# The first block's attention with scores, bias and exponential three units ahead, over four banks and four rows

**Trace summary.** One profiled execution on the slowest core, in us unless ns is written; L12 is line 12 of the kernel. 1 busy time (PEld: TensorE's weight loads), 2 busy tenths in 40 slices (PEclk: granted clock), 3 DMA queues, 4 the chain that ended last, 5 costly groups with the idle time before them and its releaser, 6 DMA issues. The chain is left out here.

```text
span 4320.5 us, 52368 instructions
## 1 busy us (share of the span) xinstructions
PE 3914.2 (91%) x19042; PEld 3185.2 (74%) x19042; DVE 2263.0 (52%) x4038; ACT 1536.5 (36%) x2638; POOL 125.4 (3%) x188
## 2 busy tenths in 40 slices
PE   5999978999899997899969998699999679898999
PEld 3887766888688776688848887588888457576887
DVE  3665564666566566366643345245555444444555
ACT  2222453222322335322245555232221454543222
POOL 1000000000100000000000000000000000000000
PEclk9999989999999998999989999899999889998999
DMA  6443202443544320244311110112121100002332
GB/s 242 134 136 102 64 25 73 137 131 117 179 131 136 98 66 23 78 137 131 112 52 49 54 40 16 54 54 63 58 63 34 55 29 1 25 1 78 95 96 77
DMA packets 98987, 350.86 MB, mean 81 GB/s; under 512 B 11043, under 2 KB 14627, under 8 KB 97912
## 3 DMA queue, kind: packets, MB, share of 16 engines
q1 hardware_dynamic: 75768, 271.50, 20.4%
q0 software_dynamic: 18304, 70.33, 5.0%
q10 hardware_dynamic: 4736, 6.62, 0.4%
HBM read 342.59 MB, written 11.06 MB: 82 GB/s over the span
## 5 line engine op out<-in xcount | busy, mean ns | idle before, releaser
L174 DVE TENSOR_TENSOR w_lo<-w_raw,w_hi 128x1024 fp32r<-128x1024 f32 x494 | 607.0, 1230 | 1165.6 <-ACT w_hi L167 1165.2
L167 ACT ACTIVATE w_hi<-w_raw 128x1024 fp32r<-128x1024 f32 x494 | 523.0, 1060 | 1867.1 <-PE ps L198 1699.1
L196 PE MATMUL ps<-h_hi,w_hi 128*128 128x512 f32 (+1 forms) x2824 | 1094.1, 387 | 66.6 <-DVE h_lo L255 35.0
L197 PE MATMUL ps<-h_lo,w_hi 128*128 128x512 f32 (+1 forms) x2824 | 1082.3, 383 | 0.0
L198 PE MATMUL ps<-h_hi,w_lo 128*128 128x512 f32 (+1 forms) x2824 | 1081.5, 383 | 0.0
L196 PEld LDWEIGHTS ps<-h_hi,w_hi 128*128 128x128 f32 x2824 | 537.2, 190 | 194.0 <-issue 54.9
L198 PEld LDWEIGHTS ps<-h_hi,w_lo 128*128 128x128 f32 x2824 | 537.2, 190 | 103.2
L197 PEld LDWEIGHTS ps<-h_lo,w_hi 128*128 128x128 f32 x2824 | 538.6, 191 | 100.1 <-issue 1.4
L196 PE MATMUL ps<-a_hi,w_hi 128*128 128x512 f32 x1472 | 548.8, 373 | 3.3 <-DVE ctx_x L454 3.3
L197 PE MATMUL ps<-a_lo,w_hi 128*128 128x512 f32 x1472 | 547.0, 372 | 0.0
L198 PE MATMUL ps<-a_hi,w_lo 128*128 128x512 f32 x1472 | 545.9, 371 | 0.0
(11 more groups left out here) (253 smaller groups left out, 4500.6 us busy)
## 6 DMA issues: line engine op xcount, KB each, us to landing
w_raw<-in_w_first SPq DMA_DIRECT2D x316, 512.0 KB, 3.6
w_raw<-in_w_mlp SPq DMA_DIRECT2D x128, 512.0 KB, 3.6
shared<-in_w_ada POOLq DMA_DIRECT2D x96, 512.0 KB, 4.3
w_raw<-in_w_even SPq DMA_DIRECT2D x26, 512.0 KB, 3.7
w_raw<-in_w_odd SPq DMA_DIRECT2D x24, 512.0 KB, 3.7
near_stage<-near_bias POOLq DMA_DIRECT2D x32, 256.0 KB, 2.9
bias_rows<-bias_line SPq DMA_DIRECT2D x1, 5120.0 KB
shared<-silu_cond POOLq DMA_DIRECT2D x4, 1024.0 KB, 5.0
```

Source lines behind the costliest of these rows:

```text
L167: act.activation(self.hi[:, n % H, :], self.raw[:, n % R, :], ACT.Copy).then_inc(self.hi_done, 1)
L174: dve.tensor_tensor(self.lo[:, n % self.n_hl, :], self.raw[:, n % self.n_raw, :], self.hi[:, n % self.n_hl, :].bitcast(F32), ALU.subtract) ...
L196: pe.matmul(out, lhs[0], rhs[0], start=start, stop=False)
L197: pe.matmul(out, lhs[0], rhs[1], start=False, stop=False)
```

**Old kernel.**

| | before |
|---|---|
| device time, median of 3 | 4327.04 us (4322.94 to 4331.87) |
| profiled execution | 4322.1 us |
| its span | 4320.5 us |
| PE busy | 3914.2 us (91%) |
| DVE busy | 2263.0 us (52%) |
| ACT busy | 1536.5 us (36%) |
| granted TensorE clock, mean | 0.955 |
| PE, DVE, ACT busy in 634 to 646 us | 12.00, 7.24, 9.57 us |
| exponentials of the first block | 578.5 to 1751.5 us, 128 of them |

**Reference program.**

```python
scores = (q @ k.T) * scale + bias          # 128 queries x 128 to 512 keys; masked keys get -1e30
m = max(scores, sink)                      # the sink in eight of the heads
p = exp(scores - m)
o = (p @ v) / (p.sum(-1) + exp(sink - m))
```

**Patch.** A new argument `ahead` says how many units the scores, the bias and the exponential run in front of the transposes. It is 3 in the first block and stays 2 elsewhere. With 3, the scores of a unit go to one PSUM bank out of four (before: to one of two pairs of banks), and the biased scores to one of four SBUF rows (before: two). The rows added are a new tensor, `deep_scores`. The widening of the queries keeps its place, `widen(u + 4)`.

```diff
-            def __init__(self, S, tmp, units, groups, turns, q_wide=None):
+            def __init__(self, S, tmp, units, groups, turns, q_wide=None, ahead=2):
+                self.ahead, self.banks, self.rows = ahead, 4 if ahead > 2 else 2, len(tmp["s"])
...
             def scores_ps(self, u, a, b):
+                if self.banks == 4:
+                    return ps[:, u % 4, a:b]
                 return ps[:, 2 * (u % 2):2 * (u % 2) + 2, :].rearrange("p a n -> p (a n)")[:, a:b]
+            def row(self, u, a, b):
+                return self.tmp["s"][u % self.rows][:, a:b]
...
# TensorE, score(u)
                     if self.q_wide is not None:
                         pe.wait_ge(self.q_ready, u + 1)
                         q = self.q_wide[:, u % 4, :]
-                    if u >= 2:
-                        pe.wait_ge(self.biased, u - 1)
+                    if u >= self.banks:
+                        pe.wait_ge(self.biased, u - self.banks + 1)
...
-                score(0)
-                score(1)
+                for u in range(self.ahead):
+                    score(u)
                 for u in range(len(units) + 1):
                     if u < len(units):
                         turn_probabilities(u)
-                        score(u + 2)
+                        score(u + self.ahead)
...
# ScalarE
-                exp(0)
-                exp(1)
+                for u in range(self.ahead):
+                    exp(u)
                 for u in range(len(units) + 1):
                     for t in self.range_of(u) if u < len(units) else ():
                         if t % 2 == 0:
                             self.copy_pt(act, lambda o, i: act.activation(o, i, ACT.Copy), t, self.by_act)
-                    exp(u + 2)
+                    exp(u + self.ahead)
                     widen(u + 4)
...
# VectorE, bias(u)
-                    if u >= 2:
-                        dve.wait_ge(self.turned, self.t_end[u - 2])
+                    if u >= self.rows:
+                        dve.wait_ge(self.turned, self.t_end[u - self.rows])
...
-                    bias(u + 2)
+                    bias(u + self.ahead)
...
-            at = attention_temps(ctx, scratch[:, 0:2, :], scratch[:, 2:4, :])
+            deep = sb(ctx, "deep_scores", [128, 2, 512])
+            at = attention_temps(ctx, [scratch[:, 0, :], scratch[:, 1, :], deep[:, 0, :], deep[:, 1, :]],
+                                 scratch[:, 2:4, :])
...
-            att = Attention(S, at, units, groups, turns, q_wide)
+            att = Attention(S, at, units, groups, turns, q_wide, 3)
```

More of the change, by code:

```diff
@@ L612, in turn_probabilities @@
                             m = pe.transpose(ps[:, 4 + t % 2, 128 * j:128 * j + 128],
-                                             tmp["s"][:, u % 2, 128 * (b + j):128 * (b + j) + 128], ident[:, :])
+                                             self.row(u, 128 * (b + j), 128 * (b + j) + 128), ident[:, :])
                         m.then_inc(self.turned, 1)
@@ L661, in exp @@
                         act.wait_ge(self.out_done, u // 8 - 1)
-                    act.activation(tmp["s"][:, u % 2, 0:n], tmp["s"][:, u % 2, 0:n], ACT.Exp,
+                    act.activation(self.row(u, 0, n), self.row(u, 0, n), ACT.Exp,
                                    bias=tmp["nm"][:, u % 16:u % 16 + 1], scale=-1.0,
@@ L720, in bias @@
                         m = dve.tensor_tensor_reduce(
-                            tmp["s"][:, u % 2, at:at + n], self.scores_ps(u, col, col + n), b, 1.0,
+                            self.row(u, at, at + n), self.scores_ps(u, col, col + n), b, 1.0,
                             unit["init"] if k == 0 else tmp["part"][:, (u + k + 1) % 2:(u + k + 1) % 2 + 1],
@@ L758, in vector @@
                     dve.memset(self.q_wide[:, :, :], 0.0).then_inc(self.q_zero, 1)
-                bias(0)
-                bias(1)
+                for u in range(self.ahead):
+                    bias(u)
                 for u in range(len(units) + 1):
@@ L1717, in even_layer @@
                 w["sin"] = stage[:, 0, :]
-                at = attention_temps(ctx, carve(0, [2, N2]), carve(2 * N2, [2, N2]))
+                at = attention_temps(ctx, [carve(0, [N2]), carve(N2, [N2])], carve(2 * N2, [2, N2]))
                 O, q_wide = carve(4 * N2, [2, 512]), carve(4 * N2 + 1024, [4, 128])
```

**Outcome.** Slower: a run takes 3.5% more time than it did.

| | before | after |
|---|---|---|
| device time, median (4 runs each) | 4325.62 us (4322.94 to 4331.87) | 4475.98 us (4471.74 to 4481.75) |
| profiled execution / its span | 4322.1 / 4320.5 us | 4473.89 / 4472.3 us |
| granted TensorE clock, mean | 0.955 | 0.928 |

The ratio is 1.0346, with a 95% interval of 1.0328 to 1.0364: the change costs about 150 us. The head of the profile's page shows nearly the same number of instructions (52368 before) and the same work for VectorE and ScalarE; only TensorE is busy for longer (3914.2 us before).

A forecast was written before the change was run, and what follows sets the result against it. The prediction took a one-unit loop, held by ScalarE's queue order, to pace the first block's attention: 4327 + 106 (loop, both layers) + 30 (TensorE clock) = 4463 us, range 4415 to 4515.

The forecast's parts named there:

- clock term: First block's attention: TensorE, idle over a third of its time, may lose full clock in part of the stretch; 30 us more.
- The main cause: First block's attention: score, bias, exponential, widening and next score form a loop over one unit, with nothing in it overlapping.
- The size of the ring: First block's attention: 2.14 us per unit against 1.31 before; 64 x 0.83 = 53 us per layer, 106 in both.
- the mean of all 64: First block's attention: units have 128 to 512 keys, 272 on average, so the 256-key unit is taken as mean.
- What the lead should save: First block's attention: TensorE's waits for exponentials, 5.2 us per layer, about 10 us in two layers, removable by more lead.
- VectorE's waits: First block's attention: the bias waits for its scores in the same loop turn as before, so these waits stay.
- Banks and rows: First block's attention: they do not help against the one-unit loop, since ScalarE's queue holds the order.
- The other side: First block's attention: widenings come early enough, only exponential waits vanish, 4317 us; chance of faster by over 0.2%: 0.03.

**Why the prediction was right, with its clock term too small.**

The forecast was 4463 us, 4415 to 4515; measured were 4475.98 us, against 4325.62 before.

**The main cause.** ScalarE widens the query of unit u+4 right behind the exponential in its program. The change moved that exponential from unit u+2 to u+3 and left the widening. So a score had to wait for the exponential of the unit just before it, and score, bias, exponential and widening became a ring over a single unit, in which nothing overlaps. Two runs show it: the kernel before, with its queries widened three units ahead in place of four and nothing else touched, took 4472.26 us; the changed kernel with the widening put ahead of the exponential took 4323.13 us, as fast as before (ratio 0.9992, 0.9982 to 1.0002).

**The size of the ring** was forecast as 2.14 us a unit of 256 keys against a pace of 1.31, 106 us in both layers. The trace after has turns of 2.12 and 2.25 us (scores at 706.40, 708.52 and 710.77) where TensorE's clock is full. One run put two products of 128 columns, of no use to the result, ahead of each score, which held the clock at 0.95 in the stretch and left the ring as it was. From the memset of the query buffers to the last score its two attentions took 153.0 and 151.6 us, against 96.9 and 98.0 before: 56.1 and 53.6 us more, about 110 in all, where 53 a layer were forecast. Taking the unit of 256 keys for the mean of all 64 held within 3 us a layer.

**The clock** was forecast to fall in part of the stretch and to cost 30 us, and this is the term that was mis-sized, a little. The granted clock of the first layer's attention fell from 0.92 to 0.60, and ten of the fifteen windows of 12 us from 574 to 754 us stood at 0.50. A turn then took 2.77 us, mostly since the score up to the bias took 1.26 us and not 0.74. The extra products, which bring the clock back, made the changed kernel 36.5 us faster (4439.48 us) and its two attentions together 41.6 us shorter, so the term is about 40 us. "Part of the stretch" was too weak: it was most of it.

**What the lead should save**, about 10 us in two layers of waits for exponentials, was rightly left out of the sum, as it cannot show under the ring. Those waits did vanish: the weight loads of the transposes waited 3.7 us for exponentials in the first layer before and 0.5 after, inside a stretch that had become 75.7 us longer. Where the ring is undone the saving shows in the attentions, and in the total only in part. With five query buffers, each widened five units ahead (a kernel in which a buffer keeps an older query in the half that should be zero, which changes the scores and not the work), the two attentions took 92.7 us each, 4.2 and 5.3 less than before, and the whole kernel 4320.72 us, ratio 0.9987 (0.9977 to 0.9996). With four buffers and the widening in front the two took 95.6 and 95.5 us, and no gain is measured in the total. Gains of this size are hard to see there: the part of the program behind the second attention, in which no edit changes a step, took 2570.5 us in the profiled execution before and from 2573.0 to 2575.8 in the others.

**VectorE's waits** for scores were forecast to stay, and that one step missed in the changed kernel: the ring took them in the first layer from 27.6 to 45.5 + 39.3 = 84.8 us. It held where the ring is undone: 28.8 us with the lead of three and the widening in front.

**Banks and rows** were forecast to be of no help against the ring, and had no term in the sum. The changed kernel with a lead of two, four banks and four rows took 4322.94 us, ratio 0.9998 (0.9988 to 1.0008).

**The other side**, 4317 us if the widenings came early enough, did not happen. Only the first four queries are widened ahead of all exponentials; for the other 60 units ScalarE's program puts the exponential of the unit before in front.

**What to carry to other kernels.**

When one stage of a software pipeline is moved a unit ahead, list every other step that shares its engine, and count for each how many units lie between it and the moved stage: a small preparing step behind it (here 0.3 us of widening) can turn a loop over two units into a loop over one. This count needs no run: add the latencies round the loop, divide by the units that it spans, and compare with the present pace. A step whose inputs are ready early belongs ahead of the stage that waits (4323.13 us here, against 4475.98 with it behind), or needs one more buffer, so that it can run a unit earlier (4320.72 us here, for one unit of lead).

**What the runs showed of the hardware.**

TensorE's clock stood at 0.50 through windows in which no single wait of TensorE was long. In the changed kernel, from 600 to 700 us, its matmuls waited 30 times for a widened query, 13.5 us in all and at most 1.0 us at a time, and twice, up to 1.9 us, where the output is turned; seven of the eight windows of 12 us from 598 to 694 us stood at 0.50, the other at 0.64. From 669 to 675 us TensorE counts as busy for 5.08 of 6 us with 18 matmul instructions at 0.50; from 706 to 712 us the clock was 1.00 with 4.42 us busy for 30. So a high busy share in the profile is no sign of a full clock. Two extra products a unit, 0.61 us at full clock, moved the stretch from 0.60 to 0.95. The Trainium skill, TensorE: Matmul & The Clock Gate, section What's actually happening, says that the throttled state is the default and that activity releases it. The run with the extra products agrees: added activity made the kernel 36.5 us faster, although it made none of its results.
